# GLA heads of layer 0: the two squared output tiles are added on the vector engine, and TensorE sums one tile

## Chip, cores and metric

The kernel runs on one NeuronCore of a Trainium2 chip, as one program. The metric is the device time of one execution in microseconds (us). The kernel before was timed three times: 2841.38, 2842.15 and 2833.48 us, median 2841.38. PE is the matrix engine (TensorE), DVE the vector engine, ACT the scalar engine, POOL is GpSimd, and SP issues the DMAs.

## What is computed

The reference is one inference step of a two-layer trunk for 256 prompt tokens and 8 sample sequences of 4 tokens (288 token columns in all). Layer 0 runs a convolution module beside GLA, a gated linear attention with four heads. The change is in GLA, where each head's output is normalised over its 256 value channels:

```python
def gla_mixer(zq, zk, zv, zg, zr, s0, w_gate, b_gate, g_norm):
    ...
    o, s_new = gla_chunked(q, heads(zk, GLA_HK), heads(zv, GLA_HV), heads(log_a, GLA_HK), s0.astype(f32))
    o = rms_norm(o, g_norm) * jax.nn.silu(heads(zg, GLA_HV))
    return o.reshape(B, T, GLA_DV).astype(zq.dtype), s_new.astype(s0.dtype)
```

`rms_norm` needs, for each token and head, the mean of the squares of `o` over the 256 channels. `s_new` is the new recurrent state of each sample sequence, 128 x 256 for each head.

## The kernel before

Channels lie on the 128 partitions and the 288 tokens in the free dimension. One head's output `o` is therefore two tiles of 128x288, in PSUM banks 2 and 3. The engines run in parallel, each in its own written order, and meet at semaphores. The big projections (lines 726 to 728) multiply weights that are split into a high and a low part, on ACT (L1235) and DVE (L1619).

Between the input projection and the output projection of layer 0 stands `mix0`, one function for each engine, with a loop over four heads (0 to 3). It has no loop registers: all four passes are written out. In one head, with the lines of the trace:

- PE transposes the values (L1076, L1079) and keys (L1084, L1086), computes attention scores (L1094, L1096), the samples' share of the old state (L1102) and the chunk sums of the state (L1111), then the output tiles (L1125 to L1132), and signals `gla_yy`. Then come 8 products for the samples' new states (L1138, 16 records) into banks SNEW_BANKS, with the signal `snew_ready`. Last, it waits for `osq_ready` and sums the squares over partitions and over both tiles: two products with a matrix of ones, `ones`, which accumulate into bank 4 (L1143, two records for each call), with the signal `ms_ready`.
- ACT squares both output tiles from PSUM into the SBUF tile `sqb` in one instruction (L1476, `osq_ready`), waits for `ms_ready`, and makes rstd with Ln and Exp (L1258, L1259), with the signal `gla_rs`. At the end it rounds the head's output into `act_hi` (L1482).
- DVE prepares the next head's gates and keys (L1923 to L1939). In head 0 alone it then writes the low parts of the convolution's output (`conv_low`, L1948 and L1949). Then it waits for `gla_yy` and `snew_ready` and updates eight sample states from PSUM (L1995), in two halves of four instructions, each of which signals `snew_used`. It multiplies norm gain and gate (L2002), waits for `gla_rs`, and makes the output from banks 2 and 3 into `sqb` (L2006, L2008, `gla_y`) and its low part `act_lo` (L2011).

PE may start the transposes of head h (h over 0) when `tok_ready` is at 3h, `snew_used` at 2h - 1 and `att_ready` at h. So the first half of the previous head's state updates is one of its conditions. SP stores the prompt state when `s_chain` is signalled and the sample states when both halves of L1995 are done, and then loads the states for the head after next into the same buffer.

Of the kernel before, what the change touches and what calls it, by code (L numbers as in the profile page):

```python
# [22 lines left out]
ALU = mybir.AluOpType  # L23
# [8 lines left out]
T = NP_TOK + NSEQ * TS  # L32
# [174 lines left out]
def build(nc, t, o):  # L207

    ctx = ExitStack()
    with ctx:  # L210
# [64 lines left out]
        ones = sb("ones", [P, P])  # L275
# [6 lines left out]
        sqb = sb("sqb", [P, 2, T])  # L282
# [51 lines left out]
        with ExitStack() as a:  # L334
# [28 lines left out]
         gstate_stored, half_done, hi_done, hid_hi_done, hid_ready, history_landed, history_zero, kl_ready,  # L363
         kl_turned, kv_landed, la_ready, la_terms, mean_ready, mean_used, mix0_consts, mix1_consts,
         mixed_ready, mixhi_done, ms_ready, nhi_done, normed, ones_set, os_copied, os_ready, os_turned,
         osq_ready, pool_links, probs_ready, probs_s_ready, pt_ready, pt_turned, pts_ready, pts_turned,
         pv_done, qk_ready, qs_ready, row_max, rstd_ready, s_chain, sadd_ready, scored, scores_ready,
         scores_s_ready, sgu_mixed, sguv_stored, sig_log, sig_ready, sig_terms, sink_exp, snew_ready,
         snew_used, split_done, sq_added, sq_ready, stat_ready, state_stored, tn_ready, tn_samples,
# [8 lines left out]
                "half_done", "hi_done", "hid_hi_done", "hid_ready", "history_landed", "history_zero", "kl_ready",  # L378
                "kl_turned", "kv_landed", "la_ready", "la_terms", "mean_ready", "mean_used", "mix0_consts",
                "mix1_consts", "mixed_ready", "mixhi_done", "ms_ready", "nhi_done", "normed", "ones_set",  # L380
                "os_copied", "os_ready", "os_turned", "osq_ready", "pool_links", "probs_ready", "probs_s_ready",
                "pt_ready", "pt_turned", "pts_ready", "pts_turned", "pv_done", "qk_ready", "qs_ready", "row_max",
                "rstd_ready", "s_chain", "sadd_ready", "scored", "scores_ready", "scores_s_ready", "sgu_mixed",
                "sguv_stored", "sig_log", "sig_ready", "sig_terms", "sink_exp", "snew_ready", "snew_used",
# [315 lines left out]
        def _(pe):  # L700
# [353 lines left out]
            def mix0():  # L1054
# [11 lines left out]
                for h in range(HEADS):  # L1066
# [71 lines left out]
                            mm = pe.matmul(ps[:, SNEW_BANKS[s], 256 * r:256 * r + 256], klm[rows, r, :], vtok_s[rows, :],  # L1138
                                           start=True, stop=True)
                    mm.then_inc(snew_ready, 1)  # L1140
                    pe.wait_ge(osq_ready, h + 1)
                    for b in range(2):
                        mm = pe.matmul(ps[:, 4, 0:T], ones[:], sqb[:, b], start=(b == 0), stop=(b == 1))  # L1143
                    mm.then_inc(ms_ready, 1)
                pe.wait_ge(snew_used, 2 * HEADS)
                pe.wait_ge(gla_y, HEADS)
                pe.wait_ge(gla_rs, HEADS)
# [43 lines left out]
            for seg, after in zip(PLAN, PLAN[1:] + [None]):  # L1191
# [9 lines left out]
                start = 0  # L1201
# [410 lines left out]
        def _(dve):  # L1612
# [305 lines left out]
            def mix0(after):  # L1918
                def gate_sum(h):

                    bg = VEC["gla_b_gate"] + h
                    dve.wait_ge(la_terms, h + 1)
                    L.link(dve.tensor_scalar(la_sum, la, vec[:, bg:bg + 1], 0.0, ALU.add, ALU.min))  # L1923
                    L.link(dve.tensor_tensor(la_sum, la_sum, la_terms_of, ALU.subtract))
                    L.link(dve.tensor_tensor_scan(gb, chunk_start[:], la_sum, 0.0, ALU.mult, ALU.add))
                    chunks = gb[:, 0:NP_TOK].rearrange("p (c s) -> p c s", s=64)
                    dve.tensor_tensor(la_terms_of[:, 0:NP_TOK].rearrange("p (c s) -> p c s", s=64),
                                      chunks[:, :, 63:64].to_broadcast([P, 4, 64]), chunks, ALU.subtract)
                    dve.tensor_tensor(seqs(la_terms_of[:, NP_TOK:T]), seqs(gb[:, NP_TOK:T])[:, :, 3:4].to_broadcast([P, NSEQ, TS]),
                                      seqs(gb[:, NP_TOK:T]), ALU.subtract).then_inc(b_ready, 1)  # L1930

                def gate_keys(h):

                    q, k = z[:, 2 * h, :], z[:, 2 * h + 1, :]
                    dve.wait_ge(e_ready, h + 1)
                    dve.tensor_tensor(gkl_of[h % 2], k, la_terms_of, ALU.mult).then_inc(kl_ready, 1)
                    dve.wait_ge(kl_ready, h + 1)
                    dve.tensor_tensor(k, k, prod[:], ALU.mult)
                    dve.scalar_tensor_tensor(q, q, float(P) ** -0.5, geb_of[h % 2], ALU.mult, ALU.mult).then_inc(qk_ready, 1)  # L1939

                dve.wait_ge(mix0_consts, 16 * 6)
                dve.wait_ge(half_done, 2 * (Z_SEG.n0 + Z_SEG.steps))
                gate_sum(0)

                def conv_low():

                    dve.wait_ge(mixhi_done, CT)
                    dve.tensor_tensor(act_lo[:, 0:CT, 0:NP_TOK], y_all, act_hi[:, 0:CT, 0:NP_TOK].bitcast(F32), ALU.subtract)  # L1948
                    dve.tensor_tensor(seqs8(act_lo[:, 0:CT, NP_TOK:T]), y_all_s, seqs8(act_hi[:, 0:CT, NP_TOK:T].bitcast(F32)),  # L1949
                                      ALU.subtract).then_inc(act_ready, CT)  # L1950

                dve.wait_ge(drained, Z_SEG.n0 + Z_SEG.steps)
                gate_keys(0)

                L.link(dve.memset(att[:], 0.0))
                L.link(dve.memset(att_s[:], 0.0))
                L.link(dve.tensor_reduce(rowmask[:], own_rows[:], AX.X, ALU.max))
                for h in range(HEADS):
                    decay = geb_of[h % 2]
                    dve.wait_ge(kl_turned, h + 1)  # L1960
                    dve.tensor_tensor(klm[:], ps[:, 7, 0:P].unsqueeze(1).to_broadcast([P, 2, P]),
                                      rowmask[:].unsqueeze(2).to_broadcast([P, 2, P]), ALU.mult).then_inc(tok_ready, 1)
                    dve.wait_ge(att_turned, h + 1)
                    for c in range(2):
                        rows = slice(64 * c, 64 * c + 64)
                        dve.copy_predicated(att[rows, :, rows], causal64[rows], ps[rows, 4, 0:P].rearrange("p (c s) -> p c s", s=64))
                    dve.copy_predicated(att_s[:], causal_s[:], ps[0:32, 4, P:P + 32]).then_inc(att_ready, 1)

                    dve.wait_ge(sadd_ready, h + 1)
                    if h:  # L1970
                        dve.wait_ge(gstate_stored, 16 * h)
                    adds = [ps[:, c % 2, 256 * (c // 2):256 * (c // 2) + 256] for c in range(4)]
                    L.link(dve.tensor_copy(gs[:, 0, :], adds[0]))
                    for c in range(1, 4):
                        ins = dve.scalar_tensor_tensor(gs[:, c, :], gs[:, c - 1, :], decay[:, 64 * c + 63:64 * c + 64],
                                                       adds[c], ALU.mult, ALU.add)
                        if c < 3:
                            L.link(ins)
                    ins.then_inc(s_chain, 1)
                    dve.wait_ge(gsig_terms, h + 1)  # L1980
                    dve.scalar_tensor_tensor(sg[:], z[:, 16 + 2 * h:18 + 2 * h, :], 0.0, sg[:], ALU.min, ALU.subtract) \
                        .then_inc(gsig_log, 1)
                    if h < HEADS - 1:
                        gate_sum(h + 1)
                        gate_keys(h + 1)
                    if h == 0:
                        conv_low()
                    dve.wait_ge(gla_yy, h + 1)
                    dve.wait_ge(snew_ready, h + 1)
                    for part in ((2, 3), (0, 1)):  # L1990
                        for s in part:
                            for r in range(2):
                                b = 4 * r + s
                                st = aring[:, h % 2, 256 * b:256 * (b + 1)]
                                ins = dve.scalar_tensor_tensor(st, st, decay[:, NP_TOK + TS * b + 3:NP_TOK + TS * b + 4],  # L1995
                                                               ps[:, SNEW_BANKS[s], 256 * r:256 * r + 256], ALU.mult, ALU.add)
                        ins.then_inc(snew_used, 1)

                    dve.wait_ge(gsig_ready, h + 1)
                    for b in range(2):  # L2000
                        gn = VEC["gla_g_norm"] + b
                        ins = dve.scalar_tensor_tensor(sg[:, b], z[:, 16 + 2 * h + b, :], vec[:, gn:gn + 1], sg[:, b],  # L2002
                                                       ALU.mult, ALU.mult)
                    L.link(ins)
                    dve.wait_ge(gla_rs, h + 1)
                    m = L.mark(dve.tensor_tensor(sqb[:], ps[:, 2:4, 0:T], rstd[:].unsqueeze(1).to_broadcast([P, 2, T]), ALU.mult))  # L2006
                    L.wait(m)
                    dve.tensor_tensor(sqb[:], sqb[:], sg[:], ALU.mult).then_inc(gla_y, 1)  # L2008
                    dve.wait_ge(mixhi_done, CT + h + 1)
                    js = slice(CT + 2 * h, CT + 2 * h + 2)  # L2010
                    dve.tensor_tensor(act_lo[:, js, :], sqb[:], act_hi[:, js, :].bitcast(F32), ALU.subtract) \  # L2011
                        .then_inc(act_ready, 2)
                dve.wait_ge(gstate_stored, 16 * HEADS)
                dve.wait_ge(conv_stored, 16 * (CT + 1))
                split_lo(after, after.n0, after.n0 % 2, 1)
# [297 lines left out]
```

## Time and profile before

| | us |
|---|---|
| median of three timed executions | 2841.38 |
| lowest and highest | 2833.48, 2842.15 |
| the profiled execution | 2838.4 |
| its span, first to last instruction | 2836.6 |
| PE busy | 2729.6 (96%) |
| weight loads busy (PEld) | 2512.1 (89%) |
| DVE busy | 1409.1 (50%) |
| ACT busy | 1147.6 (40%) |
| mean granted TensorE clock | 0.968 |

The page gives shares over the whole span; the four heads of `mix0` take about 86 us of it, from 423 to 509 us. In a timeline a row is: start in us, length in us, engine, line, operation, output <- inputs, sizes, count, and in brackets the engine's idle time before it with what ended it. The length of a row with a count is from the first start to the last end. The chain of waits follows the work that ended last back from the end; a piece named "issue" is time in which the engine waited for nothing that the profile shows.

### The profile page before, as it was taken

To read this page: it belongs to the slowest core of one execution; us is meant where nothing else is said; L and a number is where in the kernel's file an instruction comes from. 1 tells how busy PE (TensorE), PEld (TensorE's weight loads), DVE (VectorE), ACT (ScalarE), POOL (GpSimd) and SP (SyncE) were. 2 spreads that over 40 slices of the span, in tenths; PEclk is the share of its full clock that TensorE was granted. 3 is DMA by queue.
4 is the path that set the end of the run, shared out by engine and by line. 5 is a ranking of instruction groups with operands and counts; after the bars stand their busy time and mean duration, and the time that the engine had idled before them with its cause. 6 is when DMAs were issued, how large, how long until landed. Compare 5 with 4: busy or idle time off the path is not lost.

```text
span 2836.6 us, 48258 instructions
## 1 busy us (share of the span) xinstructions
PE 2729.6 (96%) x20179; PEld 2512.1 (89%) x20179; DVE 1409.1 (50%) x1897; ACT 1147.6 (40%) x1449; POOL 78.5 (3%) x104
## 2 busy tenths in 40 slices
PE   5799998999999999999999999998999999999998
PEld 1688975888888888898899899898999999999998
DVE  1599856445444433444444556645454544454444
ACT  2433254235334322333443545524444433444433
POOL 1100010010000000000000000001000000000000
PEclk8899996899999999999999999889999999999999
DMA  9767775676777788877745454424454455444453
GB/s 392 285 252 276 281 226 90 262 279 242 286 275 276 267 321 328 301 282 285 264 140 163 141 189 134 136 94 146 153 166 164 140 164 189 163 163 163 142 166 125
DMA packets 104856, 603.60 MB, mean 213 GB/s; under 512 B 24253, under 2 KB 25725, under 8 KB 43786
## 3 DMA queue, kind: packets, MB, share of 16 engines
q1 hardware_dynamic: 104714, 601.55, 60.6%
q8 instruction: 108, 1.77, 0.2%
q14 instruction: 34, 0.28, 0.0%
HBM read 592.02 MB, written 9.49 MB: 212 GB/s over the span
## 4 chain that ended last, share of the span: by engine, by line
PE 90%; DVE 4%; DMA 3%; ACT 1%; issue 1%; SPq 0%; POOL 0%; DVEq 0%; ACTq 0%
PE ps L726 27%; PE ps L728 26%; PE ps L727 26%; PE ps L933 5%; DMA pre_ring<-in_w_ada 3%; DVE cacc L1729 1%; DVE w_lo L1619 1%; PE ps L946 0%; PE ps L918 0%; DVE tn L1832 0%; DVE act_lo L1854 0%; DMA aring<-in_w_ada 0%; DMA raw<-in_w_cd 0%; DVE aring L1995 0%; PE ps L904 0%
## 5 line engine op out<-in xcount | busy, mean ns | idle before, releaser
L1619 DVE TENSOR_TENSOR w_lo<-raw,w_hi 128x2048 fp32r<-128x2048 f32 (+1 forms) x396 | 822.2, 2077 | 1089.7 <-ACT w_hi L1235 1089.6
L726 PE MATMUL ps<-act_hi,w_hi 128*128 128x288 f32 x4224 | 1261.9, 299 | 12.7 <-DVE w_lo L1619 9.0
L727 PE MATMUL ps<-act_hi,w_lo 128*128 128x288 f32 x4224 | 1248.0, 295 | 0.0
L728 PE MATMUL ps<-act_lo,w_hi 128*128 128x288 f32 x4224 | 1243.6, 294 | 0.0
L1235 ACT ACTIVATE w_hi<-raw 128x2048 fp32r<-128x2048 f32 (+1 forms) x396 | 688.4, 1739 | 1070.7 <-PE ps L728 1050.3
L726 PEld LDWEIGHTS ps<-act_hi,w_hi 128*128 128x128 f32 x4224 | 793.4, 188 | 68.5 <-issue 66.7
L728 PEld LDWEIGHTS ps<-act_lo,w_hi 128*128 128x128 f32 x4224 | 796.9, 189 | 0.0
L727 PEld LDWEIGHTS ps<-act_hi,w_lo 128*128 128x128 f32 x4224 | 794.6, 188 | 0.1
L726 PE MATMUL ps<-hid_hi,w_hi 128*128 128x288 f32 x1408 | 418.7, 297 | 0.0
L727 PE MATMUL ps<-hid_hi,w_lo 128*128 128x288 f32 x1408 | 415.4, 295 | 0.0
L728 PE MATMUL ps<-hid_lo,w_hi 128*128 128x288 f32 x1408 | 414.0, 294 | 0.0
L726 PEld LDWEIGHTS ps<-hid_hi,w_hi 128*128 128x128 f32 x1408 | 263.8, 187 | 13.4 <-issue 13.4
L728 PEld LDWEIGHTS ps<-hid_lo,w_hi 128*128 128x128 f32 x1408 | 265.1, 188 | 0.0
L727 PEld LDWEIGHTS ps<-hid_hi,w_lo 128*128 128x128 f32 x1408 | 264.3, 188 | 0.0
L933 PE MATMUL ps<-aring,cond 128*32 128x512 f32 x1280 | 155.6, 604 | 0.3 <-DMA aring<-in_w_ada 0.3
L1729 DVE SCALAR_TENSOR_TENSOR cacc<-uext,vec,cacc 128x256 f32<-128x256 f32 x232 | 112.2, 484 | 7.2
L1288 ACT ACTIVATE sg<-sg 128x288 f32<-128x288 f32 x96 | 42.7, 445 | 147.8 <-DVE sg L1667 147.8
L933 PEld LDWEIGHTS ps<-aring,cond 128*32 128x32 f32 x1280 | 33.7, 109 | 62.7 <-issue 62.7
L1305 ACT ACTIVATE sqb<-x 128x288 f32 (+1 forms) x64 | 28.4, 444 | 125.7 <-DVE x L1651 124.3
L1291 ACT ACTIVATE hid_hi<-prod 128x288 fp32r<-128x288 f32 (+1 forms) x88 | 39.1, 445 | 94.7 <-DVE prod L1678 94.7
L675 POOL TENSOR_TENSOR ssq<-ssq,sqb 128x288 f32<-128x288 f32 x74 | 63.4, 857 | 416.1 <-ACT sqb L1305 389.1
L1681 DVE TENSOR_TENSOR hid_lo<-prod,hid_hi 128x288 fp32r<-128x288 f32 (+1 forms) x88 | 40.3, 458 | 54.0 <-ACT hid_hi L1291 54.0
(306 smaller groups left out, 1573.2 us busy)
## 6 DMA issues: line engine op xcount, KB each, us to landing
aring<-in_w_ada SPq DMA_DIRECT2D x176, 1024.0 KB, 6.9
raw<-in_w_gu SPq DMA_DIRECT2D x176, 1024.0 KB, 5.2
raw<-in_w_dn SPq DMA_DIRECT2D x128, 704.0 KB, 4.1
raw<-in_w_ab SPq DMA_DIRECT2D x40, 1024.0 KB, 6.2
raw<-in_w_out SPq DMA_DIRECT2D x32, 1024.0 KB, 5.3
raw<-in_w_cd SPq DMA_DIRECT2D x26, 1024.0 KB, 5.2
pre_ring<-in_w_ada SPq DMA_DIRECT2D x16, 1024.0 KB, 10.6
aring<-in_state_glaT SPq DMA_DIRECT2D x4, 1024.0 KB, 6.6
```

What stands on the lines that cost most here:

```text
L675: pool.tensor_tensor(ssq[:], ssq[:], square_of(q + k), ALU.add).then_inc(sq_added, 1)
L726: pe.matmul(bank, w_hi[:, h, cols], hi[:, kt, :], start=begin, stop=False)
L727: pe.matmul(bank, w_lo[:, h, cols], hi[:, kt, :], start=False, stop=False)
L728: mm = pe.matmul(bank, w_hi[:, h, cols], lo[:, kt, :], start=False, stop=end)
L933: mm = pe.matmul(ps[rows:rows + 32, ADA_BANK, :], cond[:, 4 * s + j, :], aring[:, r, j * ADA_N:(j + 1) * ADA_N], start=(s == 0 and j0 == 0 ...
L1235: act.activation(w_hi[:, h, 0:w], raw[:, par, h * KT * P:h * KT * P + w], ACT.Copy).then_inc(hi_done, 1)
L1288: act.activation(sg[:, 0], sg[:, 0], ACT.Exp).then_inc(sig_ready, 1)
L1291: act.activation(at(hid_hi, ls + seg.first % BLK), prod[:], ACT.Copy).then_inc(hid_hi_done, 1)
L1305: act.activation(sqb[:, b if seg.two else (seg.q0 + par + seg.n0) % 2], at(x, j), ACT.Square).then_inc(sq_ready, 1)
L1619: dve.tensor_tensor(w_lo[:, h, 0:w], raw[:, par, h * KT * P:h * KT * P + w], w_hi[:, h, 0:w].bitcast(F32), ALU.subtract).then_inc(split_do ...
L1681: dve.tensor_tensor(at(hid_lo, j), prod[:], at(hid_hi, j).bitcast(F32), ALU.subtract) \
L1729: marks[0] = L.mark(dve.scalar_tensor_tensor(acc, row, wk, acc, ALU.mult, ALU.add))
```

## The change

PE's two products per head with `ones` become one, over the first tile of `sqb` alone. Before it, DVE adds the second tile of squares into the first, in place, and signals the new semaphore `osum_ready`, for which PE now waits. DVE waits for `osq_ready` ahead of the addition. The addition stands in DVE's order behind the next head's gates and keys (and, in head 0, `conv_low`) and ahead of the waits for the state updates. The rest of the diff declares the semaphore.

```diff
@@ PE, mix0, in the loop over heads @@
                     mm.then_inc(snew_ready, 1)
-                    pe.wait_ge(osq_ready, h + 1)
-                    for b in range(2):
-                        mm = pe.matmul(ps[:, 4, 0:T], ones[:], sqb[:, b], start=(b == 0), stop=(b == 1))
-                    mm.then_inc(ms_ready, 1)
+                    pe.wait_ge(osum_ready, h + 1)
+                    pe.matmul(ps[:, 4, 0:T], ones[:], sqb[:, 0], start=True, stop=True).then_inc(ms_ready, 1)
@@ DVE, mix0, in the loop over heads @@
                     if h == 0:
                         conv_low()
+                    dve.wait_ge(osq_ready, h + 1)
+                    dve.tensor_tensor(sqb[:, 0], sqb[:, 0], sqb[:, 1], ALU.add).then_inc(osum_ready, 1)
                     dve.wait_ge(gla_yy, h + 1)
                     dve.wait_ge(snew_ready, h + 1)
```

## Rows read from the trace of the kernel before

**Rows 1.** The page: the chain that ended last, by line.
```profile
PE ps L726 27%; PE ps L728 26%; PE ps L727 26%; PE ps L933 5%; DMA pre_ring<-in_w_ada 3%; DVE cacc L1729 1%; DVE w_lo L1619 1%; PE ps L946 0%; PE ps L918 0%; DVE tn L1832 0%; DVE act_lo L1854 0%; DMA aring<-in_w_ada 0%; DMA raw<-in_w_cd 0%; DVE aring L1995 0%; PE ps L904 0%
```

**Rows 2.** The chain in order of time around head 0's end: start, us, what.
```profile
439.80 2.29 PE ps L1143 x4
442.09 1.45 issue
443.54 1.08 PE ps L1076 x4
```

**Rows 3.** Timeline, end of head 0, 436 to 450 us.
```profile
437.40 2.09 PE L1138 MATMUL ps<-vtok_s,klm 32*128 32x256 f32 x16
437.63 0.46 DVE L1938 TENSOR_TENSOR z<-z,prod 128x288 f32<-128x288 f32 x1
438.01 0.45 DVE L1939 SCALAR_TENSOR_TENSOR z<-z,free_lo 128x288 f32<-128x288 f32 x1
...
439.12 0.62 ACT L1476 ACTIVATE sqb<-ps 128x576 f32<-128x576 f32 x1
...
441.46 0.42 DVE L1949 TENSOR_TENSOR act_lo<-uext,act_hi 128x256 fp32r<-128x256 f32 x1
441.79 3.21 DVE L1995 SCALAR_TENSOR_TENSOR aring<-aring,free_lo,ps 128x256 f32<-128x256 f32 x8
...
443.51 0.71 PEld L1076 LDWEIGHTS ps<-ident,z 128*128 128x128 f32 x4 [2.25 <-issue]
...
445.90 0.76 DVE L2006 TENSOR_TENSOR sqb<-ps,rstd 128x576 f32<-128x576 f32 x1
```

**Rows 4.** Timeline, end of head 1, 460 to 470 us.
```profile
461.20 2.09 PE L1138 MATMUL ps<-vtok_s,klm 32*128 32x256 f32 x16
461.30 0.65 ACT L1476 ACTIVATE sqb<-ps 128x576 f32<-128x576 f32 x1 [0.37 <-PE ps L1132]
...
461.83 0.45 DVE L1939 SCALAR_TENSOR_TENSOR z<-z,free_lo 128x288 f32<-128x288 f32 x1
...
463.44 3.22 DVE L1995 SCALAR_TENSOR_TENSOR aring<-aring,free_lo,ps 128x256 f32<-128x256 f32 x8 [1.15 <-PE ps L1138]
465.16 0.80 PEld L1076 LDWEIGHTS ps<-ident,z 128*128 128x128 f32 x4 [0.48 <-issue]
465.30 1.01 PE L1076 MATMUL ps<-ident,z 128*128 128x128 f32 x4
...
466.08 0.45 ACT L1259 ACTIVATE rstd<-rstd 128x288 f32<-128x288 f32 x1
...
467.55 0.76 DVE L2006 TENSOR_TENSOR sqb<-ps,rstd 128x576 f32<-128x576 f32 x1
```

**Rows 5.** Timeline, end of head 2, 480 to 490 us.
```profile
480.48 0.63 ACT L1476 ACTIVATE sqb<-ps 128x576 f32<-128x576 f32 x1
...
481.48 0.45 DVE L1939 SCALAR_TENSOR_TENSOR z<-z,free_lo 128x288 f32<-128x288 f32 x1
...
482.44 3.22 DVE L1995 SCALAR_TENSOR_TENSOR aring<-aring,free_lo,ps 128x256 f32<-128x256 f32 x8 [0.52 <-PE ps L1138]
```

**Rows 6.** Timeline, end of head 3, 500 to 510 us.
```profile
500.94 0.65 ACT L1476 ACTIVATE sqb<-ps 128x576 f32<-128x576 f32 x1 [6.32 <-PE ps L1132]
...
503.06 3.22 DVE L1995 SCALAR_TENSOR_TENSOR aring<-aring,free_lo,ps 128x256 f32<-128x256 f32 x8 [9.15 <-PE ps L1138]
```

**Rows 7.** Windows: stretch, length, busy PE PEld DVE ACT POOL, PEclk, DMA share, GB/s.
```profile
443.50:465.20 21.70, 19.13 (x118) 13.23 (x119) 13.50 (x31) 8.26 (x16) 0.00 (x0) 0.58 0.30 104
465.20:484.20 19.00, 15.57 (x119) 11.29 (x119) 13.45 (x31) 9.10 (x18) 0.00 (x0) 0.77 0.32 119
484.20:505.20 21.00, 17.31 (x117) 12.73 (x116) 10.30 (x24) 6.75 (x13) 0.00 (x0) 0.66 0.14 57
...
455.90:465.10 9.20, 9.20 (x43) 7.38 (x42) 5.21 (x13) 3.19 (x8) 0.00 (x0) 0.50 0.01 2
508.80:513.90 5.10, 5.08 (x21) 5.10 (x22) 3.05 (x2) 2.44 (x2) 0.00 (x0) 0.50 0.66 243
```

More of the change, by code:

```diff
@@ L365, in build @@
          mixed_ready, mixhi_done, ms_ready, nhi_done, normed, ones_set, os_copied, os_ready, os_turned,
-         osq_ready, pool_links, probs_ready, probs_s_ready, pt_ready, pt_turned, pts_ready, pts_turned,
+         osq_ready, osum_ready, pool_links, probs_ready, probs_s_ready, pt_ready, pt_turned, pts_ready, pts_turned,
          pv_done, qk_ready, qs_ready, row_max, rstd_ready, s_chain, sadd_ready, scored, scores_ready,
@@ L380, in build @@
                 "mix1_consts", "mixed_ready", "mixhi_done", "ms_ready", "nhi_done", "normed", "ones_set",
-                "os_copied", "os_ready", "os_turned", "osq_ready", "pool_links", "probs_ready", "probs_s_ready",
+                "os_copied", "os_ready", "os_turned", "osq_ready", "osum_ready", "pool_links", "probs_ready", "probs_s_ready",
                 "pt_ready", "pt_turned", "pts_ready", "pts_turned", "pv_done", "qk_ready", "qs_ready", "row_max",
```

## Prediction, made before the changed kernel ran

> **What bounds the kernel now.** I read the page's chain by line first: three lines of PE's weight matmuls hold 79% of it [rows 1]. So PE bounds the kernel as a whole, but that is the mean of many stages, and the change touches none of those lines. It sits in the four head passes of layer 0's GLA, from about 423 to 509 us. There I read the chain piece by piece and then the timeline of each head, asking one question of each instruction that the edit shortens: who waits for its end?
>
> The answer is not what the chain first suggests. In head 0 it has the four records of the mean-square product, L1143, for 2.29 us, then 1.45 us named "issue", then the next head's transposes, L1076 [rows 2]. "Issue" here hides a semaphore. By the code the transposes of head h+1 wait until the first half of head h's eight state updates, L1995, has released its PSUM banks. In head 0 the eight updates start at 441.79 and take 3.21 us, at steps of about 0.39 (I take 0.47 for one alone: seven steps of 0.39 and one length make 3.21), so the fourth ends at 441.79 + 3 x 0.39 + 0.47 = 443.43. The transposes load weights at 443.51, 0.08 later [rows 3]. In head 1 the same sum gives 463.44 + 1.65 = 465.09 and the load starts at 465.16 [rows 4]; head 2 repeats it. Each time within 0.08 us: the state updates on DVE release PE, not the end of L1143. Behind them DVE goes on with L2002 and L2006 without a pause. L2006 needs rstd from ACT, which follows L1143, but in head 1 rstd is done at 466.08 + 0.45 = 466.53 for a use at 467.55 [rows 4]; heads 2 and 3 repeat this distance of 1.0 us, and head 0 has more. **L1143 has slack on both sides.** It holds neither the next head's PE work nor the output on DVE.
>
> **What is removed.** Each head has two L1143 calls that leave four records; one call goes. Four records last 2.29 us in every head, so one call is 2.29 / 2 = 1.15 us, and the four heads free 4 x 1.15 = 4.6 us of PE. What lies behind it: in heads 0 to 2 the release by the fourth state update, in head 3 the output chain L2002, L2006, L2008, on which layer 0's next matmuls wait. rstd comes up to 1.15 us earlier in heads 1 to 3, where it was already 1.0 us early. So I take 0 of the 4.6 us. Were the saved time all on the path, it would be -4.6 (a rival below).
>
> **What is added on DVE.** One addition of 128x288 f32 per head, all operands in SBUF. The nearest row is the tensor_tensor L1938 of the same shape, 0.46 us. What it takes of the queue is its step to the next start, 0.38 (437.63 to 438.01) [rows 3]. Nothing on DVE waits for the sum, so I take 0.38 and keep 0.46, its whole length, as the upper end. The lower end is 0.33, the step of the 256-wide L1949.
>
> That step is also where a rule bears. L1939 starts at 438.01 although L1938 ends at 438.09 [rows 3]: the two overlap. The Trainium skill, "VectorE: DVE Perf Modes", section "The DRAIN you can't avoid", says that the next operation does not start until the pipe is empty, and allows an earlier start for one that is not held. By its first statement alone the exposed addition would cost its whole length; the row gives 0.38. The difference of 0.08 decides nothing.
>
> **Where the addition is exposed.** It stands ahead of the state updates, so each head must be asked what held those.
> - Head 0: DVE first does the convolution's low parts, of which the last, L1949, runs from 441.46 to 441.88, and the updates follow at once at 441.79. PE's last L1138 was over at 437.40 + 2.09 = 439.49, so nothing covers the addition: the updates move from 441.79 to about 442.17 [rows 3]. This is **+0.38 us**. The squares have been there since 439.12 + 0.62 = 439.74, so the new wait costs nothing of its own. But the product now waits for a sum that ends at 441.79 + 0.46 = 442.25, where it started at 439.80 [rows 2]. It ends at 442.3 + 1.15 = 443.45, before the transposes' new release at 443.43 + 0.38 = 443.81, so PE is not held further; rstd follows 1.02 later as in head 1 (463.22 + 2.29 = 465.51 to 466.53), at 444.47, against a use at 445.90 + 0.38 = 446.28. Its cover is 0.4 us on PE: an addition later by more than that would be paid in full.
> - Head 1: DVE is free at 462.28, the squares are there at 461.95, so the sum is done at 462.74. The updates wait for L1138 until 463.44 [rows 4]. Hidden, 0.7 us to spare.
> - Head 2: the keys' last operation, L1939, starts at 481.48; the addition follows at 481.86 and ends at 482.32, the next DVE start could be 482.24, and the updates began at 482.44 [rows 5]. Hidden, by 0.12 to 0.2 us. PE's product may wait for the sum a tenth or two and is still over about 1.0 us sooner than before. Upper end here 0.3.
> - Head 3: squares at 501.59, sum at 502.06, updates at 503.06 [rows 6]. Hidden by 1.0 us.
>
> **The added wait.** DVE now waits for ACT's squares ahead of everything of the head's tail: state updates, output gate, output products. Who would wait behind it: the transposes of the next head, SP's store of the states, ACT's act_hi. In heads 1 to 3 both the squares and L1138 follow the same PE product L1132, and the squares end before L1138 does: 461.95 against 463.29 in head 1 [rows 4], and at 481.11 and 501.59 in heads 2 and 3, where DVE waits for L1138 until 482.44 and 503.06 [rows 5, 6]. So DVE would have stood there in any case. PE's wait only changes its partner. No DMA is issued or moved; SP's store is 0.38 later, far from any use.
>
> **The sum.** +0.38 (head 0) + 0 + 0 + 0 = **+0.4 us**. Does a delay in head 0 reach the end? Head 1 runs from the transposes through PE products up to its L1138 at 461.20, so I take it in full. Bounds of this part: +0.1 to +1.0. Low: 0.33, less 0.1 for each of heads 1 and 2: in head 1 the first L1076 matmul starts 0.14 us behind its weight load with L1143 still in the pipe, in head 0, where PE was free, 0.03 [rows 2 to 4]. High: 0.46 in head 0, 0.3 in head 2, 0.2 for signals, judged by the 0.08 from an end to a start above.
>
> **The clock, an unknown cost.** These heads run at a mixed TensorE clock: mean granted 0.58 of full speed in head 1's stretch, 0.77 in head 2's, 0.66 in head 3's, and the same work takes 21.7, 19.0 and 21.0 us. It is at one of two levels, 1.2 GHz (0.50) and 2.4 GHz (1.00) [rows 7]. PE works differently after the edit (2.29 us less activity from 439.80, 1.15 us from 442.3), so rises and falls may land elsewhere. Per unit of clock, heads 1 and 2 give 2.7 / 0.19 = 14.2 us. All three heads at 0.50 would be 3 x (21.7 + 0.08 x 14.2) = 68.5 us against 61.7 now: +6.8. All three like head 2: 57.0, so -4.7. I take 0, since nothing in the rows says which way: the clock was low from 455.9 to 465.1 although PE was busy for all 9.2 us [rows 7]. Of the two directions I give the slow one somewhat more, since only one head of three ran above 0.7 and can lose that much. The Trainium skill, "TensorE: Matmul & The Clock Gate", section "What's actually happening", says that the throttled level is the default and activity releases it. By that rule 4.6 us less of PE work pulls towards the +6.8 end, not the -4.7 end; the stretch just named does not follow it.
>
> **The rivals.**
> - *The clock lands worse.* Place: the GLA heads and the start of the output projection. Price: up to +6.8 in the heads, and +0.4. The output projection starts at 0.50 for 5.1 us, in which 21 matmuls run at 0.24 us each, and then at 1.00 [rows 7]; a second such stretch costs about another 2.6 us. Together 0.4 + 6.8 + 2.6 = +9.8: slower than before by more than 0.3% (8.5 us). It decides only if all three heads stay at 0.50 and the slow start doubles; without the second part it is +7.2.
> - *The clock lands better.* -4.7 + 0.4 = -4.3.
> - *PE's saving is on the path.* The chain does name L1143 in head 0 [rows 2]. -4.6 + 0.4 = -4.2. Against it: the releases within 0.08 us of the fourth state update [rows 3, 4].
> - *The edit changes nothing*, because the addition finds cover in head 0 too, from slack that head 1's PE path has and I don't see: +0.0. Or the removed call was not two of the four records; the count of L1143 records will tell.
>
> **How the numbers follow.** The sum is made on the profiled execution: 2838.4 us, with a span of 2836.6. The timed runs have 2833.48, 2841.38 and 2842.15; their median is 3.0 above the profiled one. An execution's own spread (8.7 us) is far above the effect, so I place the forecast on the middle of all four, (2838.4 + 2841.38) / 2 = 2839.9, and add 0.4: **2840.3 us**. The rivals there: worse clock 2847.1, or 2849.7 in its full form; better clock 2835.6; saving on the path 2835.7; nothing 2839.9.
> Chances: forecast 0.61, worse clock 0.15 (full form 0.04 of it), better clock 0.11, saving on the path 0.05, nothing 0.08. The range goes from 2833.0 to 2847.5: it holds all but the full form, and on either side some of the spread of an execution about a rival. A measurement of this kernel can tell about 0.3% from no change. Over 0.3% slower: 0.04 for the full form and 0.01 for spread on top of +7.2, so 0.05. Over 0.3% faster: no case reaches -8.5, so 0.03 for spread on top of the two fast ones. Within: 0.92.
>
> **What the profile after would show.** L1143 with 8 records in place of 16. A new DVE line, 4 instructions of about 0.46 us. In head 0 the gap from L1949 to the first L1995 grows by 0.38, and the load of L1076 stays 1.72 us behind the first L1995 in heads 0 to 2. In heads 1 to 3 L1995 still starts 2.23 us behind the start of L1138, wherever L1138 runs at 0.50. If L1138 were to run at the full clock, it would end before the addition and uncover up to 0.38 per head. The prediction is wrong if L1076 starts sooner after L1995 than 1.7 us, if L2006 was waiting for rstd, or if the granted clock of these heads moves by more than 0.1 and stays there in every execution.

## The result

The changed kernel is a little slower. In 19 executions each, its median is 2842.91 us against 2837.71 us before, ratio 1.0018 with a 95% interval of [1.0011, 1.0025]: +5.2 us, where the forecast was +0.4. A second comparison on another occasion gave 1.0016 [1.0005, 1.0027]; one of its 12 executions ran at a granted clock of 0.646 for 3792.49 us and is left out of every ratio, mean and median here. The time lies inside the stated range, and only 2.6 us above the forecast of 2840.3. Part of that is luck: the forecast started from 2839.9, which is 2.2 us above the median of the kernel before. The change itself, +5.2 us, lies nearer to the rival "the clock lands worse" (+7.2) than to the forecast.

The profiled execution has a span of 2840.7 us against 2836.6. First the edit itself. The timeline of the changed kernel at the end of head 0, which answers to [rows 2, 3] (lines below the diff have moved: L1142 is the mean-square product, with 8 records in the whole trace where L1143 had 16; L1474 is ACT's squaring, L1987 the addition, L1947 the convolution's last low part, L1257 the end of rstd):

```profile
438.68 0.62 ACT L1474 ACTIVATE sqb<-ps 128x576 f32<-128x576 f32 x1
...
441.01 0.42 DVE L1947 TENSOR_TENSOR act_lo<-uext,act_hi 128x256 fp32r<-128x256 f32 x1
441.35 0.45 DVE L1987 TENSOR_TENSOR sqb<-sqb 128x288 f32<-128x288 f32 x1
441.71 3.22 DVE L1995 SCALAR_TENSOR_TENSOR aring<-aring,free_lo,ps 128x256 f32<-128x256 f32 x8
...
441.86 1.33 PE L1142 MATMUL ps<-sqb,ones 128*128 128x288 f32 x2 [2.11 <-DVE sqb L1987]
...
443.44 0.71 PEld L1076 LDWEIGHTS ps<-ident,z 128*128 128x128 f32 x4 [1.09 <-issue]
...
443.75 0.44 ACT L1257 ACTIVATE rstd<-rstd 128x288 f32<-128x288 f32 x1
445.83 0.76 DVE L2006 TENSOR_TENSOR sqb<-ps,rstd 128x576 f32<-128x576 f32 x1
```

The addition takes 0.36 us of DVE's queue (441.35 to 441.71). The transposes still load 1.73 us behind the first state update. Both are as forecast. Heads 1 and 2, which answer to [rows 4, 5]:

```profile
461.11 2.09 PE L1138 MATMUL ps<-vtok_s,klm 32*128 32x256 f32 x16
...
461.90 0.46 DVE L1987 TENSOR_TENSOR sqb<-sqb 128x288 f32<-128x288 f32 x1 [0.23 <-ACT sqb L1474]
463.13 1.33 PE L1142 MATMUL ps<-sqb,ones 128*128 128x288 f32 x2
463.35 3.22 DVE L1995 SCALAR_TENSOR_TENSOR aring<-aring,free_lo,ps 128x256 f32<-128x256 f32 x8 [0.99 <-PE ps L1138]
464.50 0.50 ACT L1256 ACTIVATE rstd<-ps,eps 128x288 f32<-128x288 f32 x1 [2.63 <-PE ps L1142]
...
465.07 0.72 PEld L1076 LDWEIGHTS ps<-ident,z 128*128 128x128 f32 x4 [1.44 <-issue]
465.11 1.09 PE L1076 MATMUL ps<-ident,z 128*128 128x128 f32 x4 [0.65 <-issue]
466.12 1.08 PE L1079 MATMUL ps<-ident,z 128*32 128x128 f32 x16
```

```profile
483.55 0.46 DVE L1987 TENSOR_TENSOR sqb<-sqb 128x288 f32<-128x288 f32 x1 [0.77 <-ACT sqb L1474]
...
485.00 3.22 DVE L1995 SCALAR_TENSOR_TENSOR aring<-aring,free_lo,ps 128x256 f32<-128x256 f32 x8 [0.99 <-PE ps L1138]
```

Here the addition is hidden, with 1.0 us to spare in both (462.36 to 463.35, 484.01 to 485.00). Yet head 2 ends 2.6 us later than before, counted from its start: 484.31 - 465.30 = 19.0 us before, 486.76 - 465.11 = 21.65 us after. The one wait in it that is new, DVE's 0.77 us for ACT's squares, is over before PE's L1138 is, for which DVE waits again, so it holds nothing up. The windows of the changed kernel say what is, answering to [rows 7] (length, busy PE PEld DVE ACT POOL, then PEclk, DMA share, GB/s):

```profile
443.40:465.10 21.70, 18.46 (x116) 12.85 (x117) 13.97 (x32) 9.59 (x20) 0.00 (x0) 0.58 0.28 103
465.10:486.70 21.60, 18.48 (x116) 13.01 (x116) 13.86 (x32) 9.15 (x19) 0.00 (x0) 0.58 0.28 104
486.70:507.80 21.10, 17.81 (x114) 12.23 (x114) 9.81 (x22) 6.21 (x11) 0.00 (x0) 0.58 0.14 56
```

The heads had 0.58, 0.77 and 0.66 of the full clock; now they have 0.58 each. From head 1's first transpose to the first matmul of the output projection I call **the stretch**: it was 508.82 - 443.54 = 65.3 us, and is 512.43 - 443.47 = 69.0 us. That is 3.7 of the 4.1 us between the two spans. What lies behind it is the same (2327.8 and 2328.3 us).

So theory A: the second product had kept PE active up to the next head's transposes, and without it the clock stays low. Theory B: the addition, its wait and its place in DVE's order cost the 5 us. One trace of each can't decide, since the clock moves from execution to execution.

### The profile page after: what moved, and what is told of

The parts are those of the page before. It is cut to its first block, busy times and chain, and to the rows that moved or that the text cites. A ratio compares the mean times of both kernels' runs of the same rounds, so it can differ in the third digit from the quotient of the medians.

```text
span 2840.7 us, 48246 instructions
## 1 busy us (share of the span) xinstructions
PE 2727.7 (96%) x20171; PEld 2511.5 (88%) x20171; DVE 1411.2 (50%) x1901; ACT 1147.6 (40%) x1449; POOL 78.4 (3%) x104
## 4 chain that ended last, share of the span: by engine, by line
PE 90%; DMA 4%; DVE 3%; ACT 1%; issue 1%; SPq 0%; POOL 0%; DVEq 0%; ACTq 0%
PE ps L726 27%; PE ps L728 26%; PE ps L727 26%; PE ps L933 5%; DMA pre_ring<-in_w_ada 3%; DVE cacc L1727 1%; PE ps L946 1%; DVE w_lo L1617 0%; PE ps L918 0%; DVE tn L1830 0%; DMA raw<-in_w_cd 0%; DVE act_lo L1852 0%; PE ps L904 0%; PE ps L906 0%; PE ps L905 0%
```

## The experiments

Each kernel was timed against the kernel before, and its granted clock was read in every timed execution. A number in round brackets behind a mean is its standard error. Over its 79 executions in these comparisons the kernel before has a mean clock of 0.9671 (0.0002) and a mean time of 2838.0 us. The changed kernel had 0.9643 (0.0004) in the 19 executions of the result.

**Two products over the sum.** DVE adds as in the change, PE works as before it.

```diff
-                    pe.matmul(ps[:, 4, 0:T], ones[:], sqb[:, 0], start=True, stop=True).then_inc(ms_ready, 1)
+                    for _ in range(2):
+                        mm = pe.matmul(ps[:, 4, 0:T], ones[:], sqb[:, 0], start=True, stop=True)
+                    mm.then_inc(ms_ready, 1)
```

> The changed kernel, but PE runs its product over the summed tile twice (the second overwrites the first and gives the signal). DVE's addition, its wait and its place stay; PE does as much as before the change. Theory A (the clock): the second product kept PE active up to the next head's transposes, and its removal keeps the granted clock low in the heads. Then this kernel is back with the kernel before, ratio 1.000 (+0.4 us), with the stretch from head 1's first transpose to the first output-projection matmul near 65 us (66 at most) and its granted clock near 0.66. Theory B (the addition and DVE's new wait cost the 5 us, in whatever way): ratio 1.0018 stays, stretch near 69 us.

Measured: ratio 0.9999 [0.9990, 1.0008], mean clock 0.9671. The loss is gone with the addition still there. Theory B falls: 1.0016 and more is outside the interval. But the one trace does not bear it out: its stretch was 67.1 us at 0.63, where I had written 66 at most, and that is longer than in all three traces of the kernel before below. The profiled execution was the longest of the twelve (2844.42 us, their mean is 2839.3), so the argument rests on the times and not on this stretch.

**One product, no addition.** Based on the kernel before; the second tile's squares are left out.

```diff
-                    for b in range(2):
-                        mm = pe.matmul(ps[:, 4, 0:T], ones[:], sqb[:, b], start=(b == 0), stop=(b == 1))
-                    mm.then_inc(ms_ready, 1)
+                    pe.matmul(ps[:, 4, 0:T], ones[:], sqb[:, 0], start=True, stop=True).then_inc(ms_ready, 1)
```

> The kernel before, but PE sums the first tile alone and DVE adds nothing; the second tile's squares are left out of the mean. PE's work is that of the changed kernel, DVE's that of the kernel before. Theory A (the clock): slower by 3 to 5 us, ratio 1.0013 to 1.0018, granted clock of the stretch below 0.61 and stretch 68 to 69 us. Theory B (the addition and the wait): ratio 0.998 to 1.000, since work is only taken away, stretch 65 us or less.

Measured: ratio 1.0008 [0.9999, 1.0016]; mean clock 0.9643 (0.0006), far below 0.9671; mean time 2841.9 us (0.6) against 2838.7 (0.5) of the kernel before in the same comparison. Work was only taken away, and the kernel did not become faster. The ratio is below the 1.0013 to 1.0018 that I wrote for A, and alone it does not exclude 1.000; the mean clock does not allow that nothing changed. Stretch in the trace 67.2 us at 0.63, between the two expectations.

**The changed kernel and the kernel before again.** One more timed comparison of the changed kernel, and two more traces of each.

> The changed kernel as it is, for the granted clock of many executions, which the first comparison does not have, and for a second trace. Theory A (the clock): mean granted clock over the executions 0.9643 as in the kernel with one product and no addition, against 0.9669 of the kernel before, and 3 to 6 us slower. Theory B (the addition and the wait hold the engines up): clock 0.9665 to 0.967, since then the engines wait and the clock is what it was, and 5 us slower.

> The kernel before as it is, for a second trace: how much its stretch from head 1's first transpose to the first output-projection matmul varies between executions. Theory A: 65 to 67 us with 17 us or more at the full clock; if it can be 69 us too, the one trace of each kernel shows little and the mean clock of many executions must decide.

> A third trace of the changed kernel. Its stretch was 69.0 and 66.7 us, that of the kernel before 65.3 and 63.9. Theory A: 66 us or more again, and the stretch shorter by about 0.2 to 0.35 us for each us at the full clock; theory B: 69 us whatever the clock.

> A third trace of the kernel before. Theory A: 67 us or less, on the same line of stretch against time at the full clock as all the other traces.

Measured: the changed kernel 1.0016 [1.0005, 1.0027], mean clock 0.9650 (0.0006) against 0.9672 (0.0003). The stretches, with their granted clock:

| | first trace | second | third | mean |
|---|---|---|---|---|
| before | 65.3 us, 0.66 | 63.9, 0.75 | 65.3, 0.66 | 64.8, 0.69 |
| changed | 69.0, 0.57 | 66.7, 0.65 | 68.0, 0.63 | 67.9, 0.62 |

In the means, 3.1 us of the loss are in this stretch. The first pair of traces made it look somewhat larger. Head by head, from the first transpose of each to the next one's (or to the output projection), the means are 21.4, 19.5 and 23.9 us before and 21.3, 21.3 and 25.3 after: nothing is lost in head 1, 1.8 us in head 2 and 1.4 us in head 3, the two that follow a head in which the removed product had closed PE's gap. Theory B's "69 us whatever the clock" is wrong. The slope that I wrote for A holds between two traces of the changed kernel (2.3 us for about 10 us more at the full clock) and is too steep for its third (1.0 us for 8) and for the kernel before (1.4 us for 11). Nor do all traces lie on one line: at about 20 us of full clock the changed kernel took 66.7 us and the kernel before 65.3. So the amount of full clock alone does not give the time of a trace. The 63.9 us of the kernel before were below the 65 to 67 that I wrote.

**Where the clock is high.** The traces tell more than a mean. I read the granted clock in three microseconds from 2.3 us behind the first transpose of heads 2 and 3, so close behind the mean-square products of heads 1 and 2 (PE alone: length, busy, PEclk, DMA share, GB/s). The kernel before, third trace:

```profile
469.00:472.00 3.00, 2.19 (x36) 1.00 0.76 314
489.70:492.70 3.00, 2.19 (x36) 1.00 0.78 322
```

Two products over the sum:

```profile
465.60:468.60 3.00, 2.16 (x36) 1.00 0.76 314
486.30:489.30 3.00, 2.14 (x36) 1.00 0.78 322
```

The changed kernel, first trace, then its second:

```profile
467.40:470.40 3.00, 2.11 (x24) 0.50 0.85 350
489.10:492.10 3.00, 2.16 (x24) 0.50 0.81 336
```

```profile
467.70:470.70 3.00, 2.98 (x36) 0.59 0.85 350
488.30:491.30 3.00, 3.00 (x36) 0.57 0.85 350
```

One product and no addition:

```profile
468.20:471.20 3.00, 2.10 (x24) 0.50 0.85 350
489.90:492.90 3.00, 2.13 (x36) 1.00 0.81 333
```

With a second product in the place (three traces of the kernel before, the two products over the sum, and the filler below) this is 1.00 in 10 of 10 places. With one (three traces of the changed kernel and one product without the addition) it is 1.00 in 1 of 8, 0.57 and 0.59 in two, and 0.50 in five. The two in between are no late rises: in that trace the clock was at the full level from the first transpose on, but fell after 2.8 us and came back at 6.2. In windows of 1 us the full level begins within 3 us of the first transpose and lasts about 7 to 10 us in all ten places with a second product; in the five at 0.50 it begins 6 to 9 us behind it and lasts 3 to 4. Behind head 0, where PE has a pause before the transposes in both kernels, there is no such difference: 1.00 in 1 of 3 traces of each. The timelines show the difference in what PE did before. The kernel before, end of head 1 (its L1138 stands in [rows 4]):

```profile
463.22 2.29 PE L1143 MATMUL ps<-sqb,ones 128*128 128x288 f32 x4
465.30 1.01 PE L1076 MATMUL ps<-ident,z 128*128 128x128 f32 x4
465.55 0.50 ACT L1258 ACTIVATE rstd<-ps,eps 128x288 f32<-128x288 f32 x1 [3.59 <-PE ps L1143]
466.24 0.65 PE L1079 MATMUL ps<-ident,z 128*32 128x128 f32 x16
```

From L1138 at 461.20 to L1079 PE has no gap, and the clock is at the full level from 466.24 at the latest: L1079 takes 0.65 where it takes 1.08 in the changed kernel. There L1142 ends at 464.46, and PE stands idle for 0.65 us until 465.11, because the transposes wait for the state updates as before.

**A filler behind the product.** The changed kernel, with a product of constants that nobody waits for.

```diff
                     pe.matmul(ps[:, 4, 0:T], ones[:], sqb[:, 0], start=True, stop=True).then_inc(ms_ready, 1)
+                    pe.matmul(ps[:, 7, 0:T], ones[:], chunk_start[:], start=True, stop=True)
```

> The changed kernel, and PE runs one more 288-column product behind the real one, of constants into PSUM bank 7, for which nobody waits. Theory A: PE is active again up to the transposes, clock and time as before the change, ratio 1.000, stretch 65 to 66 us. Theory B: ratio 1.0018, stretch 69 us. A rival to A, that what counts is how late the mean square is signalled and not PE's activity: ratio 1.0018 too, since the signal stays early.

Measured: 1.0007 [0.9998, 1.0016], mean clock 0.9662 (0.0005), stretch 67.1 us at 0.63. The mean clock comes about two thirds of the way back, and both places read above are at 1.00. The signal of the mean square is as early here as in the changed kernel, so the rival that its lateness counts would have left the low clock of the changed kernel. In time the interval holds 1.000 and just excludes 1.0018, but not the 1.0016 of the second comparison; how much is recovered is not settled by it.

**The filler at another place.**

```diff
                     if h < HEADS - 1:
                         gate(h + 1)
+                    pe.matmul(ps[:, 3, T:512], ones[:], chunk_start[:, 0:512 - T], start=True, stop=True)
```

> The changed kernel with one product of 224 columns of constants per head, behind the gate's product, where PE waits for the state chain; nothing behind the mean-square product. It asks whether the amount of PE's activity counts or its place ahead of the next head's transposes. Amount: about as the filler behind the product, mean clock 0.966 to 0.967, 0 to 2 us slower than the kernel before. Place: as the changed kernel, clock 0.964 to 0.9655, 4 us slower.

Measured: 1.0008 [0.9999, 1.0017], mean clock 0.9669 (0.0005), stretch 65.9 us at 0.68. The mean clock is back although nothing stands in the old place, so it does not hang on that one place. But it is high elsewhere: in the windows behind the first transposes it is 0.50 in heads 1 to 3; it rises 7 to 8 us behind them, before the filler starts, and in heads 1 and 2 it then stays up for about 10 us, past the filler, where it lasted 3 to 4 us in the changed kernel. Its mean time is 2.5 us above the kernel before (2839.6 against 2837.1, standard errors 1.0 and 0.6), so the time has not followed fully. The trace shows one reason, and the prediction had named it as a possibility: in heads 1 and 2 the state products now run at the full clock (1.15 us where they took 2.09), PE is done before DVE, and the addition is no longer hidden. In head 1 DVE goes from the keys' last operation at 458.24 to the addition at 458.61 and to the state updates at 458.98 without a pause, in head 2 it does the same, and in both PE has stood idle for 2.72 us when the sum comes. So the addition costs its 0.37 us in each of these heads too. The rest is open.

**Fillers wherever PE stands.** The changed kernel with the filler behind the product, the one at the gate, and one of 288 columns behind the transposes of the values in heads 1 to 3:

```diff
                     mm.then_inc(v_turned, 1)
+                    if h:
+                        pe.matmul(ps[:, 7, 0:T], ones[:], chunk_start[:], start=True, stop=True)
                     pe.wait_ge(kl_ready, h + 1)
```

> The last kernel with two more products of constants in each head, put where PE stands waiting: one of 288 columns behind the transposes of the values (heads 1 to 3), one of 224 columns behind the gate's product. Theory A: PE is active for more of the time, the clock rises more often, granted clock of the stretch 0.75 or more, stretch 62 us or less although PE has more work, ratio 0.997 to 0.999 of the kernel before. Theory B: fillers only delay, ratio 1.002 to 1.005.

Measured: 0.9997 [0.9988, 1.0007], mean clock 0.9687 (0.0003), stretch 61.6 us at 0.72. The stretch went as theory A has it and the clock its way, though not to the 0.75 that I wrote; the whole time did not follow: the ratio is no different from 1. Behind the stretch that execution took 2332.5 us, where the kernel before had 2327.6 to 2330.3. I don't know how much of that is chance.

Then the same with the two long pauses filled as well, four products of 224 columns in head 0 and two of 288 behind head 3; and on the kernel before, which has two products of its own, the same but none behind its products in the heads and three behind head 3 (the diff is that of the first):

```diff
+                    else:
+                        for _ in range(4):
+                            pe.matmul(ps[:, 3, T:512], ones[:], chunk_start[:, 0:512 - T], start=True, stop=True)
                     pe.wait_ge(kl_ready, h + 1)
...
+                for _ in range(2):
+                    pe.matmul(ps[:, 7, 0:T], ones[:], chunk_start[:], start=True, stop=True)
                 pe.wait_ge(snew_used, 2 * HEADS)
                 pe.wait_ge(gla_y, HEADS)
```

> The changed kernel with the fillers in three places per head, and beside them four products of 224 columns in PE's long pause of head 0 (ahead of the keys' transposes) and two of 288 in the pause behind head 3. Theory A: the output projection starts at the full clock, which is worth 2.5 us (21 matmuls at 0.24 us), and head 0 has less of the low level; mean clock above 0.9695, 4 to 8 us faster than the kernel before, ratio 0.997 to 0.9985. Rival: what fillers win in the clock they cost in PE's queue, ratio 1.000.

> The kernel before, with its two products and no addition, and the same fillers, but none behind its products in the head and three behind head 3. Theory A: the same as the last within 1 us, since PE is active for the same time; ratio 0.997 to 0.9985. If the addition itself is worth something beside the clock, the two differ.

Measured: on the changed kernel 0.9984 [0.9974, 0.9993], median 2833.82 us against 2837.59, mean clock 0.9699 (0.0008); on the kernel before 0.9990 [0.9979, 1.0000], median 2834.59, mean clock 0.9707 (0.0008). The first beats both kernels, and its rival, a ratio of 1.000, is outside the interval. The two differ by less than their intervals. Their profiled executions were the longest and the second longest of their twelve (2837.88 and 2839.38 us), so the traces show where the clock is, and not the whole gain. The timeline of the first, from the filler to the output projection:

```profile
498.29 1.92 PE L1151 MATMUL ps<-chunk_start,ones 128*128 128x288 f32 x4
502.18 0.37 PE L726 MATMUL ps<-act_hi,w_hi 128*128 128x288 f32 x1 [1.97 <-issue]
502.39 0.29 PE L727 MATMUL ps<-act_hi,w_lo 128*128 128x288 f32 x1
502.52 0.29 PE L728 MATMUL ps<-act_lo,w_hi 128*128 128x288 f32 x1
```

and its windows (columns as above, all engines), the first the stretch, the others the start of the output projection:

```profile
441.15:502.18 61.03, 52.35 (x370) 36.39 (x368) 41.28 (x92) 25.48 (x50) 0.00 (x0) 0.74 0.28 106
502.20:505.50 3.30, 3.30 (x17) 3.30 (x18) 1.53 (x2) 2.40 (x2) 0.00 (x0) 0.66 0.45 132
505.50:520.00 14.50, 13.78 (x101) 12.19 (x101) 3.82 (x2) 2.24 (x2) 0.00 (x0) 0.96 0.99 394
```

PE runs more products than in either kernel, and the stretch is 61.0 us. The output projection starts at the full clock (0.13 us from matmul to matmul) but is at the low level again within 1.6 us (0.24 us a matmul from 503.58 on, in the same timeline), and stays there for 3 us. PE had stood idle for 1.97 us just before. In the second kernel, with one filler more behind head 3 and an idle time of 1.36 us, the projection starts and stays at the full clock (PEclk 1.00 from 503.3 to 518 us), after a stretch of 63.1 us:

```profile
499.43 2.53 PE L1152 MATMUL ps<-chunk_start,ones 128*128 128x288 f32 x6
503.32 0.37 PE L726 MATMUL ps<-act_hi,w_hi 128*128 128x288 f32 x1 [1.36 <-issue]
```

So the 2.5 us expected there were won in part in the one trace and wholly in the other. That the length of the pause decides it I take for likely; with one trace of each it is not shown.

## Why the prediction failed

- **Who waits for L1143**: right. In heads 0 to 2 the transposes load 1.72 to 1.73 us behind the first state update, with one product or two. ACT starts on head 1's rstd 1.37 us behind the start of the product, where it was 2.33 (464.50 - 463.13 against 465.55 - 463.22), but it is used no sooner. None of the 4.6 us of PE came back, and the rival that put them on the path is out.
- **The cost of the addition**: right. 0.38 forecast, 0.36 measured, hidden in heads 1 to 3. By the first statement of the Trainium skill, "VectorE: DVE Perf Modes", section "The DRAIN you can't avoid", it would have been 0.45, its whole length; here too the next operation starts sooner, which the page allows for one that is not held. Two products with the addition cost nothing that the comparison could see.
- **The added wait**: right in its result. DVE waits 0.77 us for ACT's squares in head 2 and then as long again and more for PE's L1138.
- **Product length**: 1.15 forecast for one call, 1.33 measured. So the removed call freed 2.29 - 1.33 = 0.96 us a head and not 1.15, 3.8 us in all and not 4.6. Without effect, as none of it was on the path.
- **The clock, taken at 0**: this is the step that failed. The price was good: 14.2 us per unit of clock in one head, so 42.6 for three, times the fall of 0.07 in the means (0.69 to 0.62) is 3.0 us, and 3.1 were measured. Head 2 alone bears it out (clock 0.74 to 0.61 in the means, so 1.8 us, and 1.8 measured); Between single traces the price is too high: of the kernel before, 0.66 to 0.75 makes 3.8 us by it and gave 1.4, and head 3 took 24.5 us at 0.64 and 24.3 at 0.77. That the means of three meet it this closely is in part luck. What was wrong was the value chosen between the ends, and the row that it rested on. I read PE as "busy for all 9.2 us" from 455.9 to 465.1 at the low clock [rows 7] and concluded that nothing in the rows says which way. I didn't look at what came right behind it. The same stretch in two parts (columns as in [rows 7]):

```profile
455.90:461.20 5.30, 5.30 (x24) 4.98 (x23) 2.49 (x6) 2.54 (x7) 0.00 (x0) 0.50 0.02 3
461.20:465.10 3.90, 3.90 (x21) 2.39 (x20) 2.72 (x8) 0.65 (x1) 0.00 (x0) 0.50 0.00 0
```

  In the first part stand L1125 to L1132, in which the weight loads are busy nearly as long as PE; in the second L1138 and the start of L1143. L1143 ends at 465.51, and within 0.8 us of that the clock was up. So the low clock came before a rise that this work led up to, and is no sign that the work does not count. Why it took that long no run here shows. The Trainium skill, "TensorE: Matmul & The Clock Gate", section "What's actually happening", says that activity releases a throttle that is otherwise on. The traces agree, with 10 of 10 places against 1 of 8. By the rule the slow case had to be the likeliest, and I gave it 0.15. What the runs showed in place of the 0: less work of PE is less time at the full clock, 0.69 to 0.62 in the stretch, and 3.1 us.
- **The slow rival's price**: +7.2 was for all heads at 0.50. They came to 0.58 in the first trace and 0.62 in the mean, so the measured +3.7 to +5.2 lies between 0.4 and that end. The full form, a doubled slow start of the output projection, did not come: there the clock was low for 3.7 us (512.4 to 516.1) in the first trace, against 5.1 before.

What stays open: 3.1 us of the loss are seen in the stretch, from three traces of each kernel; the comparisons say 4.9 and 4.5 us in the mean (5.2 and 3.7 in the median). With 0.36 us in head 0 some 1.0 to 1.5 us are left, which three traces can miss. That taking PE's work away lowers the clock in this stage, and that giving work back raises it, is shown, and with the second product also that the time follows. How far the time follows when constants fill a pause is settled only where all pauses were filled. By what measure the chip judges the work is open, and one product alone had the full clock in 1 of 8 places.

## What to carry to other kernels

Where PE works in short pieces between waits, its work can have a second effect beside its time: here it shifted the clock at which the next pieces run. Before taking a product off PE that nobody waits for, look at what the granted clock does just behind it. Taking it away can cost, and products of constants in the pauses can gain, here 0.16% of the kernel for 17 products; one such product a head gained nothing over the kernel before. And a faster PE can uncover work on another engine that a slow one had hidden.

## What was not expected of the hardware

- A kernel that does strictly less (one product, no addition) is not faster: mean clock 0.9643 against 0.9671, mean time 3.2 us more.
- With the second product the clock was at the full level behind heads 1 and 2 in 10 of 10 places, and without it in 1 of 8; the difference in front of it is 0.96 us of work and an idle gap of 0.65 us.
- One execution is not enough for such a stage. Of the same kernel the stretch was 65.3 and 63.9 us, and 69.0 and 66.7. The means over a dozen executions separate the kernels, the clock (0.9650 against 0.9672) about as clearly as the time: 3.4 and 3.1 standard errors in the second comparison.
